# The end of a two-layer hybrid decoder step: last down projection, norm and output in two token parts

## The diff under test

Only stage 7's end is changed. LAST = 7 and PARTS = columns 0 to 319 (part 0) and 320 to 543 (part 1).

- Down blocks 0 to 3 stay; ScalarE's copy to FF now multiplies by the norm's gain (for blocks 4 to 7 too).
- Blocks 4 to 7 are computed by part: part 0 of 4, 5, 6, 7 into the four banks of `pm`; part 1 of 5; the statistics of part 0; part 1 of 6, 7, 4 into banks of `pf`; the statistics of part 1. Block 4's slots are released after its part 0, and its three units are loaded a second time ("again").
- The factors are computed per part. VectorE multiplies and adds several blocks in one instruction: part 0 as blocks 0-3 and 4-7, part 1 as 0-3, 4-5 and 6-7, with RSTF broadcast over the blocks and MO as scratch.
- Stores: SP issues four (0-3 and 4-7 of part 0; 0-3 and 6-7 of part 1), ScalarE one (4-5 of part 1), with a tally `y_out` of its own.
- In the pooling step one marker gets a name of its own (`t4s`); VectorE's instructions and waits there stay as they were.

```diff
@@ ffn_steps
-    for m in range(8):
+    for m in range(4 if g == LAST else 8):
         st += [("d", g, m, 0), ("d", g, m, 1)]
+    if g == LAST:
+        st += [("e", g, m, 0) for m in (4, 5, 6, 7)] + [("e", g, 5, 1), ("t4", g, 0)]
+        st += [("e", g, m, 1) for m in (6, 7, 4)] + [("t4", g, 1)]
@@ units_of
+    if kind == "e" and (step[3] == 0 or step[2] == 4):
+        return [(g, "again" if step[3] else "down", step[2], i) for i in range(3)]
@@ tensor
+            def end_bank(m, a):
+                if a == 0:
+                    return mbank, m % 4
+                return fbank, (3, 0, 1, 2)[m - 4]
+
+            def down_half(g, m, a):
+                banks, bank = end_bank(m, a)
+                f = banks.take(pe, ("Fe", g, m, a), bank, 1, act_done, ("ff", g, m, a))
+                kind = "again" if m == 4 and a == 1 else "down"
+                width = PARTS[a].stop - PARTS[a].start
+                for j in range(22):
+                    name = (kind, m, j // 8)
+                    wait_unit(pe, g, *name)
+                    pe.wait_ge(dve_done, ("fu", g, j))
+                    mm = pe.matmul(f[:, 0:width], unit(g, *name)[:, (j % 8) * 128:(j % 8 + 1) * 128], ACTB[:, j, PARTS[a]],
+                                   j == 0, j == 21)
+                last = m == 4 or a == 1
+                mm.then_inc(pe_done, *([("Fe", g, m, a)] + ([("used", (g, kind, m, i)) for i in range(3)] if last else [])))
+
+            def end_stats(g, a):
+                f = mbank.take(pe, ("nst", 4, g, a), a, 1, act_done, ("ln", 4, g, a))
+                for i, k in enumerate((0, 1, 2, 3, 5, 6, 7, 4)):
+                    pe.wait_ge(act_done, ("sq", 4, g, k) if k < 4 else ("sq", 4, g, k, a))
+                    mm = pe.matmul(f[:, 0:PARTS[a].stop - PARTS[a].start], ONEB[:], SQF[:, k, PARTS[a]], i == 0, i == 7)
+                mm.then_inc(pe_done, ("nst", 4, g, a))
@@ scalar
+                gain = {"scale": pc(P_G4 + g // NTILE * 8 + m)} if g == LAST else {}
+                act.act(halves(FF[:, m]), f, AF.Copy, **gain).then_inc(act_done, ("ff", g, m))
...
+            def down_half(g, m, a):
...
+                act.act(SQF[:, m, cols], f, AF.Square).then_inc(act_done, ("sq", 4, g, m, a))
+                act.act(FF[:, m, cols], f, AF.Copy, scale=pc(P_G4 + g // NTILE * 8 + m)).then_inc(act_done, ("ff", g, m, a))
+
+            def end_stats(g, a):
...
+                act.act(RSTF[:, cols], mbank.of(("nst", 4, g, a))[:, 0:cols.stop - cols.start], AF.Ln, scale=1.0 / 1024.0, bias=EPSC[:, 0:1]).then_inc(
+                    act_done, ("ln", 4, g, a))
+                act.wait_ge(act_done, ("ln", 4, g, a))
+                act.act(RSTF[:, cols], RSTF[:, cols], AF.Exp, scale=-0.5).then_inc(act_done, ("rs", 4, g, a))
+                if a == 1:
+                    act.wait_ge(dve_done, ("x4", g, 4, 1))
+                    act.dma(yT[:, g % NTILE, 4:6, cols], FF[:, 4:6, cols]).then_inc(y_out)
@@ vector
+            def end_norm(g, a):
+                cols = PARTS[a]
+                dve.wait_ge(act_done, ("rs", 4, g, a))
+                for k, n in ((0, 4), (4, 2), (6, 2)) if a == 1 else ((0, 4), (4, 4)):
+                    r = RSTF[:, cols].unsqueeze(1).broadcast_to([128, n, cols.stop - cols.start])
...
+                    dve.tt(MO[:, k:k + n, cols], FF[:, k:k + n, cols], r, ALU.mult).then_inc(dve_done, ("nt", g, k, a))
+                    dve.wait_ge(dve_done, ("nt", g, k, a))
+                    dve.tt(FF[:, k:k + n, cols], XB[g % 2][:, k:k + n, cols], MO[:, k:k + n, cols], ALU.add).then_inc(
+                        dve_done, ("x4", g, k, a))
@@ sync
+                if i - 2 == LAST:
+                    for a in range(2):
+                        cols = PARTS[a]
+                        for k, n in ((0, 4), (6, 2)) if a == 1 else ((0, 4), (4, 4)):
+                            sp.wait_ge(dve_done, ("x4", LAST, k, a))
+                            sp.dma(yT[:, LAST % NTILE, k:k + n, cols], FF[:, k:k + n, cols]).then_inc(x_out[k])
```

More of the change, by code:

```diff
@@ L2 @@
 from contextlib import ExitStack
+from itertools import zip_longest
 import concourse.bass as bass
@@ L46 @@
 AHEAD = 9
+LAST = 2 * NTILE - 1
+PARTS = (slice(0, 320), slice(320, 544))
 PIECES = ((0, 8), (8, 8), (16, 6))
@@ L176, in ffn_steps @@
         st += [("g", g, j), ("u", g, j)]
-    for m in range(8):
+    for m in range(4 if g == LAST else 8):
         st += [("d", g, m, 0), ("d", g, m, 1)]
+    if g == LAST:
+        st += [("e", g, m, 0) for m in (4, 5, 6, 7)] + [("e", g, 5, 1), ("t4", g, 0)]
+        st += [("e", g, m, 1) for m in (6, 7, 4)] + [("t4", g, 1)]
     return st
 def tail_steps(g):
+    if g == LAST:
+        return []
     return [("stats", g, 4)] + [("r4", g, k) for k in range(8)]
@@ L238, in schedule @@
         at = 0
-        for step, n in zip(ffn, places(engine, i)):
+        for step, n in zip_longest(ffn, places(engine, i)[:len(ffn)], fillvalue=0):
             order += mix[at:at + n] + [step]
@@ L472, in build_program @@
         x_in = [[Tally("x_in%d_%d" % (b_, k), 16) for k in range(8)] for b_ in range(2)]
+        y_out = Tally("y_out", 16)
         x_out = [Tally("x_out%d" % k, 16) for k in range(8)]
@@ L481, in build_program @@
         udx_in = [Tally("udx_in%d" % c, 16) for c in range(2)]
-        outs = x_out + hs_out + [cpa_out, cpb_out, cpd_out, csa_out, csb_out, csd_out, hp_out]
+        outs = x_out + [y_out] + hs_out + [cpa_out, cpb_out, cpd_out, csa_out, csb_out, csd_out, hp_out]
         tallies = [pe_done, act_done, dve_done] + w_in_slot + [cst_in, par_in, pw_in, id_in, sa_in, sb_in, sd_in]
@@ L509, in source @@
                 l, kind, i = name[0] // NTILE, name[1], name[2]
-                if kind == "down":
+                if kind in ("down", "again"):
                     k0, nk = PIECES[name[3]]
@@ L531, in gpsimd @@
             for i, (name, slot) in enumerate(units):
-                unit_key = (name[0] // NTILE,) + name[1:]
+                unit_key = (name[0] // NTILE, "down" if name[1] == "again" else name[1]) + name[2:]
                 src, copy, w = source(name)
@@ L751, in down @@
                 mm.then_inc(pe_done, *([("Fd", g, m)] + [("used", (g, "down", m, i)) for i in range(3)] if a == 1 else []))
+            def end_bank(m, a):
[21 more added lines that the diff above has]
+                mm.then_inc(pe_done, ("nst", 4, g, a))
             steps = {"stats": stats, "ac": ac, "au": au, "ab": ab, "bp": bp, "dg": dg, "da": da, "bw": bw, "cv": cv, "cq": cq,
+                     "e": down_half, "t4": end_stats,
                      "cf": cf, "gg": gg, "ln1": ln1, "v": v, "ca": ca, "cb": cb, "hn": hn, "wo": wo, "g": gate, "u": up,
@@ L931, in down @@
                     act.wait_ge(x_out[m], ("x", g - 1))
-                act.act(halves(FF[:, m]), f, AF.Copy).then_inc(act_done, ("ff", g, m))
+                gain = {"scale": pc(P_G4 + g // NTILE * 8 + m)} if g == LAST else {}
+                act.act(halves(FF[:, m]), f, AF.Copy, **gain).then_inc(act_done, ("ff", g, m))
                 act.act(halves(SQF[:, m]), f, AF.Square).then_inc(act_done, ("sq", 4, g, m))
+            def down_half(g, m, a):
+                banks = mbank if a == 0 else fbank
+                cols = PARTS[a]
+                f = banks.of(("Fe", g, m, a))[:, 0:cols.stop - cols.start]
+                act.wait_ge(pe_done, ("Fe", g, m, a))
+                act.wait_ge(x_out[m], ("x", g - 1))
+                act.act(SQF[:, m, cols], f, AF.Square).then_inc(act_done, ("sq", 4, g, m, a))
+                act.act(FF[:, m, cols], f, AF.Copy, scale=pc(P_G4 + g // NTILE * 8 + m)).then_inc(act_done, ("ff", g, m, a))
+            def end_stats(g, a):
+                cols = PARTS[a]
+                act.wait_ge(pe_done, ("nst", 4, g, a))
+                act.wait_ge(dve_done, ("x4", g - 1, 7))
+                act.act(RSTF[:, cols], mbank.of(("nst", 4, g, a))[:, 0:cols.stop - cols.start], AF.Ln, scale=1.0 / 1024.0, bias=EPSC[:, 0:1]).then_inc(
[5 more added lines that the diff above has]
+                    act.dma(yT[:, g % NTILE, 4:6, cols], FF[:, 4:6, cols]).then_inc(y_out)
             steps = {"sq": sq, "stats": stats, "ac": ac, "bp": bp, "bw": bw, "dg": dg, "cv": cv, "zb": zb, "ln1": ln1, "ln2": ln2,
+                     "e": down_half, "t4": end_stats,
                      "ln4": ln4, "cq": cq, "cf": cf, "p1b": p1b, "p1c": p1c, "p1d": p1d, "gg": gg, "v": v, "ca": ca, "cb": cb,
@@ L1048, in pb @@
                     dve.wait_ge(dve_done, ("t3s", g, c))
-                    dve.tt(T2s[:, :, 15:23], T1s[:, :, 15:23], T1s[:, :, 7:15], ALU.add).then_inc(dve_done, ("t2s", g, c))
-                dve.wait_ge(dve_done, ("t2s", g, c))
+                    dve.tt(T2s[:, :, 15:23], T1s[:, :, 15:23], T1s[:, :, 7:15], ALU.add).then_inc(dve_done, ("t4s", g, c))
+                dve.wait_ge(dve_done, ("t4s" if c == 1 else "t2s", g, c))
                 for lo, hi, Tw, Ts in ((0, 64, T1, T1s), (64, 128, T2, T2s)):
@@ L1278, in r4 @@
```

(22 more changed lines are left out.)

## The program it belongs to

```
h = rmsnorm(x, norm_ffn_pre[l])
ff = (jax.nn.silu(h @ w_gate[l]) * (h @ w_up[l])) @ w_down[l]
x = x + rmsnorm(ff, norm_ffn_post[l])
```

## Baseline

| | us |
|---|---|
| runs shown | 1687.6, 1689.64, 1891.82 |
| their median | 1689.64 |
| the profiled execution | 1688.21 |
| span of its slowest core (core 1) | 1686.7 |
| spans of the other cores | 1682.4 to 1685.6 |
| TensorE's mean granted clock, by core | 0.976 to 0.980 of full |

### One profiled run, no edit

How to read it: one execution, slowest core, us unless ns; L and a number is a source line. 1 busy time by engine, 2 the same in 40 slices (tenths; PEclk the granted TensorE clock), 3 DMA queues, 4 the chain that set the end, 5 groups by cost and what they waited for, 6 DMA issues and landing times.

```text
span 1686.7 us, 37948 instructions; the slowest of 8 cores (1682.4 to 1686.7 us)
## 1 busy us (share of the span) xinstructions
PE 1582.3 (94%) x14064; PEld 1280.3 (76%) x14064; DVE 838.8 (50%) x1790; ACT 744.2 (44%) x1173; POOL 516.9 (31%) x966
## 2 busy tenths in 40 slices
PE   5756999999999999999999999999999999999995
PEld 3534877888878877888778888788877888788884
DVE  4745553435553565445653755535654455535212
ACT  2545356333555325543356435553255533564111
POOL 3401433323234333323423233122233422222220
PEclk9957999999999999999999999999999999999998
DMA  9923897876669867648956697676588975545542
GB/s 218 245 71 107 192 205 183 157 208 208 165 147 193 284 172 204 162 144 251 220 167 169 198 235 187 122 130 225 158 190 201 216 245 142 151 125 161 173 133 91
DMA packets 127060, 301.71 MB, mean 179 GB/s; under 512 B 23424, under 2 KB 36864, under 8 KB 126592
## 3 DMA queue, kind: packets, MB, share of 16 engines
q0 software_dynamic: 90688, 246.67, 59.2%
q1 hardware_dynamic: 36192, 52.60, 9.8%
HBM read 289.30 MB, written 70.97 MB: 214 GB/s over the span
## 4 chain that ended last, share of the span: by engine, by line
PE 83%; ACT 7%; DVE 5%; issue 3%; DMA 1%; SPq 1%; DVEq 0%; ACTq 0%
PE pf L95 53%; PE pm L95 30%; ACT L101 3%; SPq L131 1%; ACT RSTM L101 1%; DVE NTMP L112 1%; DMA XB<-xT 1%; ACT TMPF L101 1%; DVE H L112 1%; ACT MR L101 1%; ACT KTOK L101 1%; DVE FFR L104 1%; DVE MR L112 0%; ACT FFR L101 0%; DMA UDX<-FFR 0%
## 5 line engine op out<-in xcount | busy, mean ns | idle before, releaser
L95 PE MATMUL pf<-HF,WR 128*128 128x272 bf16 x5632 | 674.3, 280 | 7.6 <-ACT TMPF L101 6.9
L95 PEld LDWEIGHTS pf<-HF,WR 128*128 128x128 bf16 x5632 | 546.3, 98 | 116.8 <-issue 16.8
L131 POOL DMA_DIRECT2D WR<-wb x530 | 284.7, 539 | 750.4 <-PE pf L95 437.3
L95 PE MATMUL pf<-ACTB,WR 128*128 128x272 bf16 x2816 | 332.9, 279 | 0.0
L95 PEld LDWEIGHTS pf<-ACTB,WR 128*128 128x128 bf16 x2816 | 274.1, 98 | 51.7 <-issue 1.4
L95 PE MATMUL pm<-H,WR 128*128 128x272 bf16 x2240 | 275.1, 283 | 13.5 <-ACT FFR L101 3.9
L104 DVE TENSOR_TENSOR ACTB<-pf,TMPF 128x544 bf16<-128x544 f32 x176 | 127.4, 724 | 293.1 <-PE pf L95 222.2
L95 PEld LDWEIGHTS pm<-H,WR 128*128 128x128 bf16 x2240 | 218.0, 98 | 66.4 <-issue 25.0
L101 ACT ACTIVATE TMPF<-pf 128x544 f32<-128x544 f32 x176 | 109.6, 623 | 305.3 <-PE pf L95 283.3
L101 ACT ACT_TABLE_LOAD x116 | 148.8, 1283 | 66.4 <-PE pm L95 38.1
L101 ACT ACTIVATE MR<-pm 128x544 f32<-128x544 f32 (+4 forms) x184 | 94.6, 524 | 180.2 <-PE pm L95 180.0
(11 more groups left out here) (124 smaller groups left out, 1281.7 us busy)
## 6 DMA issues: line engine op xcount, KB each, us to landing
WR<-wb POOLq DMA_DIRECT2D x498, 256.0 KB, 3.8
wb<-WR POOLq DMA_DIRECT2D x158, 256.0 KB, 6.6
WR<-w_down_u POOLq DMA_DIRECT2D x64, 256.0 KB, 5.8
WR<-w_gate_u POOLq DMA_DIRECT2D x43, 256.0 KB, 6.0
WR<-w_up_u POOLq DMA_DIRECT2D x43, 256.0 KB, 6.3
WR<-w_in_u POOLq DMA_DIRECT2D x40, 256.0 KB, 9.2
XB<-xT SPq DMA_DIRECT2D x32, 272.0 KB, 9.7
x<-FFR SPq DMA_DIRECT2D x32, 272.0 KB, 9.1
```

The source lines that it names most:

```text
L95: return Ins(self.h and self.h.matmul(out, lhsT=lhsT, rhs=rhs, start=start, stop=stop))
L131: return Ins(self.h and self.h.dma_start(out=out, in_=in_))
```

## Expected

Matmuls fill nearly the whole span; the change targets the serial tail, where TensorE idles during VectorE's 12.30 us. Last addition 1674.46 instead of 1683.43 saves 8.97 us: 1688.21 - 8.97 = 1679.2 us; range 1676.8 to 1683.0, own range 1677.5 to 1680.3.

## Timing with the edit

Change in run time: -0.58%.

The changed kernel takes 1680.85 us (median; four runs of 1677.91 to 1681.11); against the kernel before the ratio is 0.9942, interval 0.9925 to 0.9959. A fifth run took 1853.24 us, and one of the kernel before 1891.82: in such runs the cores of one die show a lower granted clock than the others, and the ratio leaves them out. The profiled execution took 1680.85 us with a span of 1679.3 on its slowest core, core 2.

The account below looks back on a forecast made before the run.

Parts of the forecast that it names:

- Rival 1: Last down blocks on TensorE: narrow matmuls are held by their weight loads, 1.2 us later, 1680.4 us; chance 0.10.
- the rule set beside it: Trainium skill on TensorE: a weight load takes 107 ns for 128 columns, which would add 0.97 us over 88 narrow matmuls.
- the 256-column matmuls at 112 ns: TensorE matmuls seen at 112 ns, not 109.2; as a floor, they would add 1.4 us over 88 narrow matmuls.
- The clock line: Profile page's line for TensorE's granted clock, read as full (2.4 GHz) from the second slice almost to the end.
- the two times of need: When TensorE wants reloaded weights: block 7's first piece at 1654.65, block 4's second at 1665.1, with 2.2 and 1.6 us spare.
- Rival 4: Block 4's second weights land late: beyond a 4.6 us landing each us moves the end by one; chance 0.02.
- The threshold of 13.6 us: Landing time of block 4's second weights (4.6 + 9.0) from which the kernel would be slower than before.
- no drain: ScalarE's table load: no drain expected in the chain; the skill's 1.38 us drain would make the end that much later.
- Rival 2: VectorE's norm: long instructions pay the fixed price for each block, 3.5 us more, 1682.7 us; chance 0.08.
- Rival 3: Output stores: each row has a fixed price whatever its length, 1.7 us more, 1680.9 us; chance 0.11.
- a term I had left unchanged: End of the kernel: from the last addition to the span's end, taken as the same 3.27 us.

## Review

### Why the prediction was right, point by point

The mechanism held: the order of the steps, what waits for what, and the lengths on TensorE, ScalarE and VectorE. Missed were the end behind the last addition, the overlap of the stores, the price of late weights and the place where the tail begins. Times below are from the end of down block 3, forecast and then measured on core 2.

| step | forecast | measured |
|---|---|---|
| 88 wide matmuls | 11.95 | 11.95 |
| 22 and 66 narrow ones | 8.43 | 2.11 and 6.32 |
| VectorE starts part 0 | 17.69 | 17.72 |
| second factors ready for VectorE | 23.5 | 23.4 |
| VectorE's work | 10.81 | 10.81 |
| last addition to the end | 3.27 | 2.99 |
| tail | 31.77 | 31.52 |

- TensorE: columns plus 2.5 ns held at 320 and 224, and down to 96 in an experiment. Rival 1 and the rule set beside it fall; the 256-column matmuls at 112 ns remain unexplained.
- The clock line was misread: the earlier trace rows have 5 and 7 in the third and fourth slice, so the clock is full from the fifth slice on and not from the second. The sum doesn't use it.
- Weights: landings of 2.8 to 3.8 us, no wait. By the prediction's own terms the two times of need come out later than it says: 1661.11 + 2 x 2.11 = 1665.33 for block 4's second weights instead of 1665.1, and 1645.96 + 3 x 2.99 = 1654.93 for block 7's instead of 1654.65; both only add to the spare time. Rival 4 didn't occur, but its price was mis-sized: "beyond a landing of 4.6 us each us moves the end by one". With the order changed, 2.5 us of idle time cost 2.5 us of tail on the three cores that had one wait and kept their clock, and 2.5 to 2.7 us cost 4.0 to 4.3 on the four whose clock fell. The threshold of 13.6 us from which the kernel would be slower leaves this out; how far it was too high wasn't tried.
- ScalarE: one table load, 1.28 us, and Ln right behind it; no drain stands in the chain.
- VectorE: 1.49, 1.09 and 0.62 us for 1280, 896 and 448 elements. Rival 2 falls.
- Stores: by the rows below (DMA by queue, 1660 to 1680: packets, MB, share of 16 engines) they held the engines for 31.2% of 16 x 20 us over 2128 packets, 47 ns a packet of 1050 bytes on average, against 79 for 1940 on average in the earlier trace rows. By bytes 43 was due, by rows 79. Rival 3 falls. The last landing is 2.1 us as before; what follows the last addition is 0.2 us shorter on the mean of the cores, a term I had left unchanged. That each store is out before the next begins didn't hold: the second, of 640 KB, was issued at 1671.65 and landed at 1675.91, and the third was issued at 1673.85. The last was issued at 1676.38, behind that landing, so this cost nothing at the end.

```profile
q1 hardware_dynamic: 1856, 2.00, 27.9%
...
q10 hardware_dynamic: 272, 0.23, 3.3%
```

- The time: 1679.2 forecast, 1680.85 measured. That is outside the forecast's own range (up to 1680.3) and next to the times of rivals 1 and 3 (1680.4 and 1680.9); the number alone would speak for them, and only the steps rule them out. The tail was 0.2 us shorter than forecast; the 1.65 us too much, and those 0.2, come from the start, as core 2 began its tail 1.8 us later than the slowest core of the execution that I summed from. The sum started from the profiled execution, 1688.21, near the low end of the kernel's runs, and no step speaks of where the tail begins. That the time came so close is in part luck, as this place differs by 6.3 us from core to core here.

Of the 9.17 us, with the changed kernel as the end of a series: joining blocks in one part 1.7 us, the folded gain and the larger last store included; cutting into two parts, with all else at the end, 1.1 more; moving the first statistics 6.4 more.

### What to carry to other kernels

Where a norm follows the last matmuls, every element of its output waits for sums over all of them; cutting the tokens in two lets the first part's norm run under the second part's matmuls, and of the splits tried here it paid most where the first part's VectorE work was about as long as the matmuls, statistics and factors that remained. Many small VectorE instructions undo much of it: cut the tokens, and join the features. When weights must be read twice, put other blocks between the release of the slots and the second use, as the wait alone isn't the whole price of being late.

### What the runs showed of the hardware

- A pair of 128x128 weight load and matmul goes at 43 ns with 96 columns.
- After 2.5 to 2.7 us without matmuls the granted clock fell to half on four cores of one execution, on two of them while they were working again and on two 0.2 to 0.4 us before, and stayed at full on the four others; the waits of 0.2 to 0.4 us with 96 columns left it at 1.00 on core 1.
- The length of the tail repeats from core to core within 0.1 us before and after the change and within 0.3 in the experiments without a long wait on TensorE, while its beginning differs by 3 to 7 us, and by 17 in one execution.
